# A streaming encoder step on one core: three blocks joined into one, with x split beside earlier work

## What was changed

The three blocks become one: what were the blocks' programs are now functions, called one after the other on each engine. `xk_hi` and `xk_lo` take the place in memory of the first stage's `xg_hi` and `xg_lo`, and are made beside the last eight output chunks, two tiles a chunk. `xb_hi` and `xb_lo` are made beside the 16 chunks of the second key group, one tile a chunk. Buffers of the later stages are laid out anew, and where a later stage writes over what an earlier one reads, single waits stand instead of the end of a block. The last value transposes and their copies come beside the first query chunks. Lines that are only indented anew are left out.

```diff
-        with nc.Block() as block:
-            @block.scalar
-            def _(act):
+        def mix_scalar(act):
...
+            def high_xk(ks, tile):
+                for m, k in enumerate(ks):
+                    wait(act, acc_free[(tile + m).turn(4)], (tile + m).rounds(4) + 1)
+                    act.activation(xk_hi[:, k, :], xT[:, k, :], ACT.Copy,
+                                   scale=par[:, GKV0 + k:GKV0 + k + 1]).then_inc(xk_hi_made, 1)
+            def chunk(kind, h, n, j, tile):
+                if (kind, h.a) == ("o", LAST) and j:
+                    high_xk((2 * j - 2, 2 * j - 1), tile + -2)
-                state_turns(ahead, lambda kind, h, n, j, tile: None, event, head0)
+            state_turns(ahead, chunk, event, head0)
+            high_part(act, Count(C_OUT + 2))
+            high_xk((14, 15), Count(A_OUT - 2))
...
+        def mix_vector(dve):
+            def low_xk(ks):
+                for k in ks:
+                    dve.wait_ge(xk_hi_made, k + 1)
+                    dve.scalar_tensor_tensor(xk_lo[:, k, :], xT[:, k, :], par[:, GKV0 + k:GKV0 + k + 1],
+                                             xk_hi[:, k, :].bitcast(F32), ALU.mult, ALU.subtract).then_inc(xk_lo_made, 1)
             def chunk(kind, h, n, j, tile):
+                if (kind, h.a) == ("o", LAST) and j:
+                    low_xk((2 * j - 2, 2 * j - 1))
                 if kind == "o":
                     add_out(n, j, tile)
             state_turns(ahead, chunk, event, head0)
+            low_part(dve, Count(C_OUT + 2))
+            low_xk((14, 15))
...
+        def mix_tensor(pe):
             pe.wait_ge(n_taken, HEADS)
+            for b in range(3):
+                pe.wait_ge(b_free[b], USES * HEADS // 3)
...
+        def kv_sync(sp):
-                for b in range(3):
-                    sp.wait_ge(t_free[b], 3 * GROUPS)
-                store_values(sp, Count(GROUPS - 1), last_out)
...
+        def kv_scalar(act):
             def turn(g, first=False):
                 for n, j, tile in steps(g):
+                    if j or not first:
                         high_part(act, n + 2)
-                        if first and j < 2:
-                            high_x(8 + 4 * j)
-                        if first and 2 <= j < 6:
-                            squares(4 * (j - 2))
+                    if first and 1 <= j < 5:
+                        squares(4 * (j - 1))
+                    if g.a == 1:
+                        high_xb(j)
+            def high_xb(k):
+                act.activation(xb_hi[:, k, :], xT[:, k, META:T], ACT.Copy,
+                               scale=par[:, GB0 + k:GB0 + k + 1]).then_inc(xb_hi_made, 1)
-                high_x(0)
-                high_x(4)
             turn(Count(0), first=True)
             for k in range(1, GROUPS):
                 turn(Count(k))
-                values_by_token(Count(GROUPS - 1))
...
+        def kv_vector(dve):
             def turn(g, first=False):
                 for n, j, tile in steps(g):
+                    if j or not first:
                         low_part(dve, n + 2)
-                        if first and j < 2:
-                            low_x(8 + 4 * j)
-                        if first and 2 <= j < 6:
-                            sums(4 * (j - 2))
+                    if first and j == 0:
+                        settings()
+                    if first and 1 <= j < 5:
+                        sums(4 * (j - 1))
+                    if g.a == 1:
+                        low_xb(j)
-                low_x(0)
-                low_x(4)
...
+        def kv_tensor(pe):
             turn(Count(0), first=True)
             for k in range(1, GROUPS):
                 turn(Count(k))
+            def last_values():
                 taken_all(Count(A_FOX - 4))
                 by_token(vf, Count(GROUPS - 1), 6)
+            counted["values"] = last_values
...
+        def fox_sync(sp):
             for n, kind, g, j, _, _ in order[SLOTS:]:
                 fox_load(sp, n, kind, g, j)
+                if (kind, g, j) == ("Z", 0, 0):
+                    for b in range(3):
+                        sp.wait_ge(t_free[b], 3 * GROUPS)
+                    store_values(sp, Count(GROUPS - 1), last_out)
...
+        def fox_gpsimd(pool):
+            pool.wait_ge(used, C_FOX)
+            settled(own, cell[:, :])
             kc_load(0)
             gq_load(0)
             kt_load(0)
...
+        def fox_scalar(act):
-                high_x(0)
-                high_x(4)
             for n, kind, g, j, tile, events in order:
                 if n.a + 2 < C_FOX + len(order):
                     high_part(act, n + 2)
                 if (kind, g) == ("Q", 0):
-                        if j < 2:
-                            high_x(8 + 4 * j)
+                    if j == 3:
+                        counted["values out"](Count(GROUPS - 1))
+                    if j == 7:
+                        act.wait_ge(k_out, 48 * GROUPS)
+                        act.wait_ge(kT_out, 16 * GROUPS)
...
+        def fox_vector(dve):
+            def set_attention():
+                dve.wait_ge(used, C_FOX)
                 dve.memset(v_all[:, 2, :], 0.0)
                 dve.memset(F2[:, :].bitcast(F32), 0.0).then_inc(fox_set, 1)
-                low_x(0)
-                low_x(4)
             for n, kind, g, j, tile, events in order:
                 if n.a + 2 < C_FOX + len(order):
                     low_part(dve, n + 2)
                 if (kind, g) == ("Q", 0):
-                        if j < 2:
-                            low_x(8 + 4 * j)
+                    if j == 1:
+                        set_attention()
+                    if j == 4:
+                        set_rows()
+                    if j == 7:
+                        dve.wait_ge(k_out, 48 * GROUPS)
+                        dve.wait_ge(kT_out, 16 * GROUPS)
...
+        def fox_tensor(pe):
             for n, kind, g, j, tile, events in order:
-                    if (kind, g) == ("Q", 0) and j < 4:
-                        pe.wait_ge(xb_lo_made, 4 * (j + 1))
+                if (kind, g, j) == ("Q", 0, 0):
+                    pe.wait_ge(xb_lo_made, KD)
...
+                if (kind, g, j) == ("Q", 0, 2):
+                    counted["values"]()
+                if (kind, g, j) == ("Q", 0, 7):
+                    for b in range(3):
+                        pe.wait_ge(t_free[b], 3 * GROUPS)
+                    pe.wait_ge(lf_taken, 1)
...
+        with nc.Block() as block:
+            @block.tensor
+            def _(pe):
+                mix_tensor(pe)
+                kv_tensor(pe)
+                fox_tensor(pe)
```

More of the change, by code:

```diff
@@ new lines, in mix_sync, with xm_load, qkv_load, z_load @@
+        def mix_sync(sp):
+            def xm_load(n, h, j):
+                col = h.times(HD) + CW * (j // 4)
+                src = i["a_w_in"][0, 512 * (j % 4):512 * (j % 4 + 1), bass.ds(col.value, CW)]
+                load_chunk(sp, n, src)
+            def qkv_load(n, h, j):
+                w = (i["a_wq"], i["a_wk"], i["a_wv"])[j // 2]
+                src = w[0].rearrange("h r c -> (h r) c")[bass.ds(h.times(HD).value, HD),
+                                                         CW * (j % 2):CW * (j % 2 + 1)]
+                load_chunk(sp, n, src)
+            def z_load(n, h, j):
+                col = h.times(HD) + (INNER + CW * (j // 4))
+                load_chunk(sp, n, i["a_w_in"][0, 512 * (j % 4):512 * (j % 4 + 1), bass.ds(col.value, CW)])
+            def out_load(n, h, j):
+                load_chunk(sp, n, i["a_w_out"][0, bass.ds(h.times(HD).value, HD), CW * j:CW * (j + 1)])
+            sp.dma_start(rows[0:16, 4, :], i["a_norm_g"].rearrange("a (m p) -> (a m) p", p=P)).then_inc(gain_in, 16)
+            def x_load(b):
+                part = slice(b * D // 4, (b + 1) * D // 4)
+                sp.dma_start(x_tok[META:P, 0, part], i["x_prompt"][0, 0:112, part]).then_inc(x_in[b], 16)
+                sp.dma_start(x_tok[:, 1, part], i["x_prompt"][0, 112:240, part]).then_inc(x_in[b], 16)
+            FIRST = ("x0", 0, "x1", 1, 2, "x2", 3, "x3")
+            for step in FIRST:
+                if isinstance(step, str):
+                    x_load(int(step[1]))
+                else:
+                    xm_load(Count(step), Count(0), START[step])
+            for n in range(SLOTS, 8):
+                xm_load(Count(n), Count(0), START[n])
+            def turn(h):
+                for n, j, _ in mix_steps(h):
+                    if j < 8:
+                        xm_load(n, h + 1, j)
+                    else:
+                        qkv_load(n, h, j - 8)
+            turn(Count(0))
+            for k in range(1, LAST):
+                turn(Count(k))
+            for n, j, _ in last_z[:4]:
+                z_load(n, Count(0), j)
+            for n, j, _ in last_qkv:
+                qkv_load(n, Count(LAST), j - 8)
+            for n, j, _ in last_z[4:]:
+                z_load(n, Count(0), j)
```

(241 more changed lines are left out.)

3345 lines of the change are left out of this document (1546 added, 1799 removed).

## The program it belongs to

```python
def mlstm_layer(x, ...):
    xm, z = jnp.split(rmsnorm(x, norm_g) @ w_in, 2, axis=-1)
    ...
    y = (h * jax.nn.silu(z)) @ w_out
    return x + y.astype(x.dtype), new_buf, C, n, m

def shared_kv(x, kv_norm_g, w_kvf, b_f, k_norm_g):
    kvf = rmsnorm(x, kv_norm_g) @ w_kvf
    k = rmsnorm(kvf[..., :B_WIDTH].reshape(bsz, seq, B_HEADS, B_HEAD_DIM), k_norm_g)
    v = kvf[..., B_WIDTH:2 * B_WIDTH].reshape(bsz, seq, B_HEADS, B_HEAD_DIM)
    logf = jax.nn.log_sigmoid(kvf[..., 2 * B_WIDTH:].astype(jnp.float32) + b_f.astype(jnp.float32))
    return k, v, logf

def fox_layer(x, q_pos, f_q, k, v, f_k, k_pos, norm_g, w_in, q_norm_g, w_out, blocked):
    q, z = jnp.split(rmsnorm(x, norm_g) @ w_in, 2, axis=-1)
    q = rmsnorm(q.reshape(bsz, seq, B_HEADS, B_HEAD_DIM), q_norm_g)
    ...
    y = (o * jax.nn.silu(z)) @ w_out
    return x + y.astype(x.dtype)
```

## Baseline

| | |
|---|---|
| time, median of 3 | 1770.97 us (1770.44 to 1771.78) |
| the profiled execution's own time | 1768.48 us |
| its span in the trace | 1766.7 us |
| TensorE matmul busy | 1726.1 us, 98% |
| TensorE weight load busy | 1649.9 us, 93% |
| VectorE busy | 1101.2 us, 62% |
| ScalarE busy | 829.2 us, 47% |
| granted TensorE clock, mean | 0.993 |
| stage of the keys | from 1090.7 us, last product at 1330.7 us |
| stage of the attention | first product at 1344.2 us |

### Profiler output for the unedited kernel

How to read it: one execution, slowest core, us unless ns; L and a number is a source line. 1 busy time by engine, 2 the same in 40 slices (tenths; PEclk the granted TensorE clock), 3 DMA queues, 4 the chain that set the end, 5 groups by cost and what they waited for, 6 DMA issues and landing times. The chain is left out here.

```text
span 1766.7 us, 29726 instructions
## 1 busy us (share of the span) xinstructions
PE 1726.1 (98%) x11935; PEld 1649.9 (93%) x11935; DVE 1101.2 (62%) x2075; ACT 829.2 (47%) x1375; POOL 292.2 (17%) x572
## 2 busy tenths in 40 slices
PE   7999999999989999999999999999997999999998
PEld 6999999999988998999999989999997998999998
DVE  5867665776666766667666677554546536554654
ACT  4555545554663452534435244544444454534443
POOL 1201111011233132321323211021101000000000
PEclk9999999999999999999999999999998999999999
DMA  6546554565664675755756554365667454554533
GB/s 183 169 148 182 181 174 153 163 199 168 191 215 160 198 239 154 222 179 181 238 159 219 170 170 144 117 208 177 200 197 248 140 160 138 171 174 139 165 97 113
DMA packets 244233, 309.27 MB, mean 175 GB/s; under 512 B 14008, under 2 KB 219600, under 8 KB 244096
## 3 DMA queue, kind: packets, MB, share of 16 engines
q1 hardware_dynamic: 214352, 215.32, 39.9%
q0 software_dynamic: 29200, 91.23, 15.1%
q10 hardware_dynamic: 544, 0.82, 0.2%
HBM read 260.53 MB, written 46.79 MB: 174 GB/s over the span
## 5 line engine op out<-in xcount | busy, mean ns | idle before, releaser
L157 DVE TENSOR_TENSOR w_lo<-raw,w_hi 128x1024 fp32r<-128x1024 f32 x400 | 485.8, 1221 | 343.5 <-ACT w_hi L152 341.6
L152 ACT ACTIVATE w_hi<-raw 128x1024 fp32r<-128x1024 f32 x400 | 414.3, 1055 | 129.6 <-PE acc L179 110.2
L177 PE MATMUL acc<-xg_hi,w_hi 128*128 128x304 f32 x1024 | 317.4, 310 | 2.8 <-DVE w_lo L157 2.8
L179 PE MATMUL acc<-xg_hi,w_lo 128*128 128x304 f32 x1024 | 310.4, 303 | 0.0
L178 PE MATMUL acc<-xg_lo,w_hi 128*128 128x304 f32 x1024 | 310.1, 303 | 0.0
L104 POOL TENSOR_TENSOR cell<-cell 1x1 f32<-1x1 f32 x158 | 68.1, 431 | 1182.5 <-DVE xc_lo L889 306.2
L177 PEld LDWEIGHTS acc<-xg_hi,w_hi 128*128 128x128 f32 x1024 | 194.2, 190 | 5.7 <-issue 2.2
L178 PEld LDWEIGHTS acc<-xg_lo,w_hi 128*128 128x128 f32 x1024 | 194.8, 190 | 0.8
L179 PEld LDWEIGHTS acc<-xg_hi,w_lo 128*128 128x128 f32 x1024 | 194.4, 190 | 0.0
L177 PE MATMUL acc<-xb_hi,w_hi 128*128 128x288 f32 x512 | 157.2, 307 | 10.4 <-DVE xb_lo L2558 9.4
L177 PE MATMUL acc<-xk_hi,w_hi 128*128 128x304 f32 x512 | 157.9, 308 | 3.7 <-DVE xk_lo L2020 3.7
(11 more groups left out here) (543 smaller groups left out, 3722.0 us busy)
## 6 DMA issues: line engine op xcount, KB each, us to landing
raw<-in_a_w_in SPq DMA_DIRECT2D x128, 512.0 KB, 4.0
raw<-in_a_w_out SPq DMA_DIRECT2D x64, 512.0 KB, 4.3
raw<-in_w_kvf SPq DMA_DIRECT2D x64, 512.0 KB, 4.7
raw<-in_b_w_in SPq DMA_DIRECT2D x64, 512.0 KB, 4.6
raw<-in_b_w_out SPq DMA_DIRECT2D x32, 512.0 KB, 3.5
raw<-in_a_wq SPq DMA_DIRECT2D x16, 512.0 KB, 4.0
raw<-in_a_wk SPq DMA_DIRECT2D x16, 512.0 KB, 3.6
raw<-in_a_wv SPq DMA_DIRECT2D x16, 512.0 KB, 4.4
```

What stands on the lines that cost most here:

```text
L152: act.activation(w_hi[:, s, :, :], raw[:, s, :, :], ACT.Copy).then_inc(hi_made, 1)
L157: dve.tensor_tensor(w_lo[:, s, :, :], raw[:, s, :, :], w_hi[:, s, :, :].bitcast(F32), ALU.subtract).then_inc(lo_made, 1)
L177: pe.matmul(acc[b][:, 0:width], wh, x_hi[:, k0 + k, :], start=st, stop=False)
L179: mm = pe.matmul(acc[b][:, 0:width], wl, x_hi[:, k0 + k, :], start=False, stop=last and k == 3)
```

## Expected

TensorE was taken to bound the kernel; 14.1 us of idle time and 3.2 us of slow clock made 17.3 us at most, with 1 to 2 us allowed for new stalls: 1755 us, range 1751 to 1761.

## Timing with the edit

Run time went down by 1.2%.

The changed kernel takes 1749.33 us (median of 4, 1749.07 to 1749.39), against 1770.70 us (median of 4) for the kernel before in the same comparison: a ratio of 0.988, with a 95% interval of 0.986 to 0.990. In two later comparisons the kernel before had medians of 1768.35 us (9 executions) and 1768.37 us (14).

A forecast was written before the change was run, and what follows sets the result against it.

The forecast's parts named there:

- Idle time of 14.1 us at the joints: TensorE's waits at the joints to the attention (9.4 and 1.0 us) and to the keys (3.7 us) all go.
- Half clock of 3.2 us behind the joints: Slow clock after each joint goes: 1.4 us (mean 0.92 over 18 us) and 1.8 us (0.70 over 6 us).
- 17.3 us at most: Upper limit of the whole gain: 14.1 us of idle time and 3.2 us of slow clock at the two joints.
- 1 to 2 us of new stalls: Allowance for new stalls, with all caches of the first attention group loaded beside weights already in flow.
- The base: Time of the kernel before from which the forecast counted, 1770.97 us.
- The forecast's rival, splits that hold back the weight parts behind them: Each of 8 output and 16 key chunks waits 0.92 us: 22 us, about 1776 us; chance of slower 0.02.

## Looking back

### Why the prediction was wrong about the size

The direction and the main mechanism were right: TensorE bounds the kernel, and the gain is idle time taken out of its stream at two joints between stages, together with the half clock that came after it. The time was 1749.33 us where 1755 us was forecast, below the low end of 1751 us.

**The main cause of the outcome, with its sum.** TensorE no longer stops where one stage joins the next: counted from the first add into x, the trace is 20.1 us shorter, 15.0 us of it idle time of TensorE and 5.1 us half clock. At the joint to the attention TensorE had waited 9.4 us, and 1.0 us ahead of the value transposes, and lost 1.7 us to half a clock: 12.1 us. At the joint to the keys it had waited 3.7 us and lost 1.7 us: 5.4 us. At the norm of x it had waited 0.6 us and lost 1.7 us: 2.3 us. Together 19.8 us; the other 0.3 us is in small gaps. Putting the parts back brings the waits back. With a block's end at the joint to the attention, the last value transposes, copies and stores ahead of it and all else as changed, the kernel took 1761.77 us, and TensorE stood idle 9.1 us; with the split of x for the attention at the head of its stage as well, it took 1762.57 us. With the split of x for the keys at the head of its stage it took 1756.82 us, with 3.8 us idle. Put back, the parts cost more than they had before (15.3 us for the whole second joint, 7.0 us for the split for the keys and 2.4 us for a late norm, in the traces), so the shares are read from the trace before and the runs show the causes.

**Idle time of 14.1 us at the joints: right.** The forecast added up 9.4, 1.0 and 3.7 us, and all three waits are gone from the trace.

**Half clock of 3.2 us behind the joints: nearly right.** By stretches of 1 us it was 1.7 us at each, 3.4 us.

**"17.3 us at most": wrong; this is the step that failed first.** The forecast took the idle time and the half clock at the two joints for all that there was to gain, and looked for half clock right behind them only. A third stretch lay 35 us behind the first joint, where TensorE waited only 0.6 us for the norm of x, and then ran at a mean clock of 0.59 for 4 us. In the changed kernel the sums of squares start one chunk earlier and no split of x stands ahead of them, and both the wait and the half clock are gone. With three needless multiplications ahead of the norm's signal in the changed kernel, the wait came back as 0.67 us, the mean clock was 0.57 for 4 us, and the trace grew by 2.4 us: a wait of 0.6 us was worth 2.3 us. No run put the later sums back alone; with the split of x for the keys back at the head of its stage and the sums still early, a wait of 0.24 us came back there, without half clock.

**1 to 2 us of new stalls (1.3 us in the sum): wrong.** There were none. The splits beside the last output chunks left VectorE 0.48 us idle before each pair of adds, where 1.37 us of idle time less 0.92 us of work had promised 0.45 us; no row of the trace waits for the split of x for the attention; and while the caches were loaded beside running weights TensorE was never idle for more than 0.1 us in any stretch of 1 us between 1137 and 1372 us.

**The base.** The third stretch (2.3 us), the stalls (1.3 us) and the half clock behind the joints (0.2 us) are 3.8 us of the 5.7 us by which the forecast was too high, and the small gaps are 0.3 us more. The rest, some 1.6 us, does not come from the stretch behind the first add: the forecast counted from 1770.97 us, while the execution that its waits were read from took 1768.48 us, and later medians of the kernel before were 1768.4 us. How much half clock falls into the first 565 us of an execution was not predicted and is not an effect of the change.

**What the wait at the second joint was made of.** The forecast took the 9.4 us as one. In the trace before, the next block began 6.2 us after TensorE's last transpose, and the split took the 3.2 us after that. Alone in the changed kernel, the split at the head of the attention cost 2.6 us of idle time (1750.88 us), the block's end with the last value transposes, copies and stores ahead of it 9.1 us, and with that value work moved behind the end 11.9 us, in 7 us of which no engine worked and no transfer ran. So the greater part was the block's end itself. It was not the landing of the last stores: with the block's end put back the last key store was down 6.6 us before the next block began, and in the kernel before the last value store landed 0.8 us after it. Why the block's end takes 2.7 us longer in these kernels than before stays open, and so does what it waits for.

**The forecast's rival, splits that hold back the weight parts behind them (22 us, 1776 us):** it did not happen; the splits fit into VectorE's idle time.

### What to carry to other kernels

A stage's end that all engines wait for can cost far more than its longest instruction, 9.1 us at one joint here, or nothing that shows, as at the other. Look at when the next block begins, and put work of the next stage beside the last of this one, with single waits where memory is written over. When a wait of TensorE is priced, go through the granted clock in fine windows over the whole stage, not just behind the long waits: here a wait of 0.6 us next to one-column products cost four times its length. An allowance for stalls that no row shows moved this forecast 1.3 us the wrong way, as the added work had been priced by an engine's idle time in the trace, and fit.

### What the runs showed of the hardware

The clock's fall does not follow the length of the wait alone. It fell to half after a wait of 0.67 us with twelve one-column products behind it (1.7 us lost), but not after one of 0.24 us with the same products behind it, and not after a wait of 2.61 us at the head of the attention, with twelve transposes ahead of it and weight products behind. A wait of 3.8 us at the head of the keys went with 2.8 us lost, where one of 3.7 us had gone with 1.7 us. Where a stretch lies within such a fall the clock reads 0.50, as in the 7 us of silence at the block's end, and else 1.00; a mean of 0.57 or 0.59 holds both. The Trainium skill, "TensorE: Matmul & The Clock Gate", Part 1, says that the gate's recorded events know only half and full rate. These rows agree.

Most traces have such falls in the first 565 us as well, and of differing length in kernels that are the same there. Two stretches each of the changed kernel and of the one with the split at the attention's head, in the columns of the busy times above:

```profile
18.00:30.00 12.00, 9.85 (x45) 8.26 (x46) 8.19 (x14) 5.01 (x8) 0.00 (x0) 0.72 0.83 249
520.00:534.00 14.00, 9.69 (x38) 7.16 (x37) 8.13 (x11) 10.31 (x15) 5.88 (x13) 0.88 0.53 158
```

```profile
18.00:30.00 12.00, 11.33 (x73) 9.49 (x72) 8.60 (x16) 7.29 (x12) 0.00 (x0) 1.00 0.86 249
520.00:534.00 14.00, 12.31 (x43) 9.07 (x43) 6.17 (x8) 8.50 (x11) 5.51 (x12) 0.76 0.70 200
```

At the start the one fell to a mean of 0.72 and the other not at all, which is 0.28 x 12 = 3.4 us at most. Differences of two or three microseconds between kernels are therefore read from a point behind these places, and not from whole times.

And a block's end can last with nothing to wait for that the profile shows: in three kernels the next block began some 9.4 us after GpSimd had issued its last store, which lands 3.3 to 3.6 us after it is issued, and in the kernel before 6.6 us after it. At the joint to the keys in the kernel before, GpSimd had issued nothing for 24.5 us, and ScalarE began the next block's work 0.3 us after the last add. That GpSimd's store is what makes the difference was not tested.
